# Seven block products for eight in the first feed-forward part of a two-block transformer kernel

## What was changed

FFN0 is done by `seven`, as the other four feed-forward parts are: chunks 0, 1, 2, 5 and 10 token tile by token tile, the chunks (3,4), (6,7) and (8,9) as pairs with seven block products for eight, everything unrolled. The functions `ffn`, `wide_part` and `load_ffn` go. The row g2 keeps its arithmetic, but its accumulator, its landing buffers and the finished row move to other places of the arena, it is loaded one block of 128x1024 at a time (two blocks before), and its two spreading products stand in and behind the third pair. GpSimd also issues FFN0's three adding DMAs, behind its work on g2.

```diff
@@ -51,14 +50,14 @@
 
 
 CONV, FFN0, FFN1, AB, FFN2, FFN3, FOX, FFN4 = range(8)
-SEVEN = (FFN1, FFN2, FFN3, FFN4)
+SEVEN = (FFN0, FFN1, FFN2, FFN3, FFN4)
 SEVEN_UNITS = 42
 UNITS = {CONV: 16, AB: 11, FOX: 16, **{s: SEVEN_UNITS for s in SEVEN}}
 BASE = {}
 _n = 0
 for _s in range(8):
     BASE[_s] = _n
-    _n += UNITS.get(_s, FFN_UNITS)
+    _n += UNITS[_s]
 TOTAL = _n
 
 
...
@@ -244,9 +242,8 @@
         conv_y = part(10272, CCT, SEQ)
         xnT = part(9248, KT, SEQ)
 
-        gate_rest = part(7616, 2, SEQ)
-        gate_s = part(8128, 2, SEQ)
-        up_rest = part(8640, 2, SEQ)
+        gate2_row = part(0, D)
+        gate2_acc = part(2048, D)
 
         alibi = part(0, SWA_HQ, 384)
         rep = part(3072, 4, CCT, REP_W)
...
@@ -705,7 +680,7 @@
             n += 16
             sp.dma_start(sinks[:, :], w["swa_sinks_2"].to_broadcast([P, SWA_HQ])).then_inc(misc_landed, 16)
             sp.dma_start(zf_raw[:, :, :], fox_in[:, :, 3 * D:3 * D + FOX_H]).then_inc(misc_landed, 16)
-            load_ffn(FFN0)
+            load_seven(FFN0)
             load_seven(FFN1)
             n = BASE[AB]
...
@@ -872,63 +832,6 @@
                         if quick and k == 1 and h == 0:
                             mm.then_inc(y_first, 1)
                 return mm
...
-                def wide_end(j):
-
-                    wide_part(n, 1, (0, 1), j).then_inc(gate_ps, 1)
-                    wide_part(n, 1, (2, 3), j).then_inc(w_used, 1)
-                    pe.wait_ge(hT_ok, NCH * f + j)
-                    down_part(n + 1, hT_hi, hT_lo, 0, 0, isinstance(j, int), False, j)
-                    down_part(n + 1, hT_hi, hT_lo, 0, 1, isinstance(j, int), False, j).then_inc(w_used, 1)
-
-                wide_part(n - 1, 0, (0, 1), 1)
-                pe.wait_ge(hid_done, 4 * f + 2)
-                wide_part(n - 1, 0, (2, 3), 1).then_inc(w_used, 1)
-                turn_hid(4)
-                wide_end(1)
-                with pe.Fori(2, NCH - 1) as i:
-                    pe.wait_ge(gate_sum, v - 1 + i)
-                    wide_part(n - 1, 0, (0, 1), i)
-                    pe.wait_ge(up_sum, v - 1 + i)
-                    wide_part(n - 1, 0, (2, 3), i).then_inc(w_used, 1)
-                    wide_end(i)
-
...
@@ -1030,6 +933,10 @@
                     pe.wait_ge(quad_out, 6 * i + 5)
                     seven_part(n + at[6], *block_of(1, 1), a, False)
 
+                def gate_row(h):
+
+                    pe.matmul(ps[:, 3, :], ones[:, :], gate2_acc[:, h * 512:(h + 1) * 512], start=True, stop=True).then_inc(ada_ps, 1)
+
                 first_units(s, (0, 1))
                 second_unit(s, 1)
 
...
@@ -1082,11 +989,22 @@
                         turn_pair(3, 1)
                     if i == 2:
                         down(33, 7)
+                        if s == FFN0:
+                            pe.wait_ge(ada_p_done, KT)
+                            gate_row(0)
 
                 pair(2, (28, 29, 31, 32, 34, 35, 36), 0, 2, 1, fill_third)
 
+                if s == FFN0:
+                    pe.wait_ge(ada_row_a, 3)
+                    gate_row(1)
                 pe.wait_ge(c_ok, 3 * pair_no(s, 2) + 1)
-                row_first(n + 37, (2, 3))
+                if s == FFN0:
+                    row_part(n + 37, 0, 0, (2, 3))
+                    pe.wait_ge(ada_row_a, 4)
+                    row_part(n + 37, 0, 1, (2, 3)).then_inc(w_used, 1)
+                else:
+                    row_first(n + 37, (2, 3))
                 pe.wait_ge(quad_hid, 2 * pair_no(s, 2) + 2)
                 turn_pair(1, 0)
...
-            def ffn(s):
-                f, n = ffn_index(s), BASE[s]
-                v = weight_count(n)
-
...
-                def wide(j):
-
-                    split(n + 2, j)
-                    act.wait_ge(gate_ps, WIDE * f + j)
-                    act.activation(gate_rest, ps[:, 2:4, SEQ:2 * SEQ], ACT.Copy).then_inc(gate_rest_ok, 1)
-                    act.wait_ge(gate_sum, WIDE * f + j)
-                    act.activation(sil, gate_s, ACT.Silu).then_inc(sil_wide, 1)
-                    act.wait_ge(w_used, v + 3 * j)
-                    act.activation(up_rest, ps[:, 0:2, SEQ:2 * SEQ], ACT.Copy).then_inc(up_rest_ok, 1)
-                    split(n + 3, j)
-                    act.wait_ge(hid_wide, WIDE * f + j)
-                    act.wait_ge(w_used, v + 1 + 3 * j)
-                    act.activation(hT_hi[:, :, :], hid, ACT.Copy).then_inc(hT_hi_ok, 1)
-                    split(n + 4, j)
-
-                act.wait_ge(gain_ok, 1)
-                gates(0)
...
@@ -1792,14 +1656,24 @@
 
                 def silu_first(p):
                     act.wait_ge(c_ok, 3 * pair_no(s, p) + 1)
-                    act.activation(s_1, s_1, ACT.Silu, scale=token_factor(s, 0)).then_inc(quad_out, 1)
+                    act.activation(s_1, s_1, ACT.Silu, scale=factor(0)).then_inc(quad_out, 1)
 
                 def silu_second(p, o, bank):
                     act.wait_ge(c_ok, 3 * pair_no(s, p) + 2)
                     act.wait_ge(w_used, n + o + 1)
-                    act.activation(u_3, ps[:, bank, :], ACT.Silu, scale=token_factor(s, 1)).then_inc(quad_out, 1)
-
-                act.wait_ge(x_rstd, 2 * x_event(s) + 2)
+                    act.activation(u_3, ps[:, bank, :], ACT.Silu, scale=factor(1)).then_inc(quad_out, 1)
+
+                def factor(t):
+                    return 1.0 if s == FFN0 else token_factor(s, t)
+
+                def gate_row(h):
+                    act.wait_ge(ada_ps, 4 + h)
+                    act.activation(gate2_row[:, h * 512:(h + 1) * 512], ps[:, 3, :], ACT.Copy).then_inc(ada_row_a, 1)
+
+                if s == FFN0:
+                    act.wait_ge(gain_ok, 1)
+                else:
+                    act.wait_ge(x_rstd, 2 * x_event(s) + 2)
                 gates(0, (0, 1))
                 hi(3, 4)
                 turned(0, 4)
...
@@ -1851,9 +1725,14 @@
                 hi(34)
                 silu_first(2)
                 copy(32, 0, u_2)
+                if s == FFN0:
+                    gate_row(0)
                 hi(35, 36)
                 copy(34, 0, u_3)
-                hi(37, 38)
+                hi(37)
+                if s == FFN0:
+                    gate_row(1)
+                hi(38)
                 silu_second(2, 36, 0)
                 hi(39)
...
@@ -2228,7 +2107,7 @@
                     dve.wait_ge(ada_row_a, 4)
                 if b <= FFN0:
                     dve.wait_ge(w_used if t else y_tok0, weight_count(y_unit(b)) if t else b + 1)
-                    dve.tensor_tensor(tmp[:, t, :], output(t), rows[:, 2 if b else 1, :], ALU.mult).then_inc(t_done, 1)
+                    dve.tensor_tensor(tmp[:, t, :], output(t), gate2_row if b else rows[:, 1, :], ALU.mult).then_inc(t_done, 1)
                     scale = 1.0
                 else:
                     e = 2 * (b - FFN1) + t
...
-                def wide(j):
-
-                    dve.wait_ge(gate_rest_ok, WIDE * f + j)
-                    dve.tensor_tensor(gate_s, ps[:, 2:4, 0:SEQ], gate_rest, ALU.add).then_inc(gate_sum, 1)
-                    split(n + 2, j)
-                    dve.wait_ge(hT_ok, NCH * f + j)
-                    dve.wait_ge(up_rest_ok, WIDE * f + j)
-                    dve.tensor_tensor(hid, ps[:, 0:2, 0:SEQ], up_rest, ALU.add).then_inc(up_sum, 1)
-                    dve.wait_ge(up_sum, WIDE * f + j)
-                    dve.wait_ge(sil_wide, WIDE * f + j)
-                    dve.tensor_tensor(hid, hid, sil, ALU.mult).then_inc(hid_wide, 1)
-                    split(n + 3, j)
-                    dve.wait_ge(hT_hi_ok, NCH * f + 1 + j)
-                    dve.tensor_tensor(hT_lo[:, :, :], hid, hT_hi[:, :, :].bitcast(F32), ALU.subtract).then_inc(hT_ok, 1)
-                    split(n + 4, j)
-
...
@@ -2453,8 +2291,9 @@
                     dve.scalar_tensor_tensor(h, h, -1.0, v, ALU.mult, ALU.mult).then_inc(quad_hid, 1)
 
                 c = 2 * x_event(s)
-                dve.scalar_tensor_tensor(stat[:, 0, EPS_Y:EPS_Y + 2], stat[:, 1, c:c + 2], EPS, stat[:, 1, c:c + 2],
-                                         ALU.mult, ALU.mult).then_inc(eps_y_ok, 1)
+                if s != FFN0:
+                    dve.scalar_tensor_tensor(stat[:, 0, EPS_Y:EPS_Y + 2], stat[:, 1, c:c + 2], EPS, stat[:, 1, c:c + 2],
+                                             ALU.mult, ALU.mult).then_inc(eps_y_ok, 1)
                 hidden(0, (0, 1))
...
@@ -2919,32 +2758,38 @@
 
 
...
+            def gate2_slot(k):
+                return part((k % 2) * D, D)
+
+            def load_gate2(k):
+                pool.dma_start(gate2_slot(k), ada_w[:, k, GATE2 * D:(GATE2 + 1) * D]).then_inc(ada_p_landed[k % 2], 16)
+
+            def gate2_chunk(k):
+                pool.wait_ge(ada_p_landed[k % 2], 16 * (ADA_CH // 2 + k // 2 + 1))
+                link(pool.tensor_scalar(gate2_slot(k), gate2_slot(k), cond[:, k:k + 1], None, ALU.mult))
```

(161 more changed lines are left out.)

## What the kernel has to compute

```python
def swiglu(h, w_in, w_out):
    gate, up = jnp.split(h @ w_in, 2, axis=-1)
    return (jax.nn.silu(gate) * up) @ w_out
...
        sh1, sc1, g1, sh2, sc2, g2 = ada_terms(cond_lat, ada_w[i], ada_b[i])
...
        x = x + g1 * yl
        x = x + g2 * swiglu(modulate(rmsnorm(x, norm2_g[i]), sh2, sc2), ffn_w_in[i], ffn_w_out[i])
```

## Where the time went without the edit

| | before |
|---|---|
| time, median of 3 runs | 1273.91 us (1272.44 to 1274.1) |
| the profiled execution's own time | 1274.0 us |
| its span in the trace | 1272.3 us |
| TensorE matmul busy | 1254.9 us (99%) |
| VectorE busy | 971.4 us (76%) |
| ScalarE busy | 743.1 us (58%) |
| GpSimd busy | 154.3 us (12%) |
| granted TensorE clock | 0.998 of full speed |
| DMA moved | 265.51 MB, mean 209 GB/s |

### Its profile

The page is one execution under the profiler, slowest core; times in us unless marked ns, Lnnn a source line. Parts: engine busy times, 40 slices in busy tenths (PEclk is TensorE's granted clock), DMA queues, the critical chain, the costliest instruction groups (busy, mean ns, idle before and its releaser), DMA issues. The chain is left out here.

```text
span 1272.3 us, 17142 instructions
## 1 busy us (share of the span) xinstructions
PE 1254.9 (99%) x6759; PEld 1032.7 (81%) x6759; DVE 971.4 (76%) x989; ACT 743.1 (58%) x922; POOL 154.3 (12%) x132
## 2 busy tenths in 40 slices
PE   8999999999999999999999999999999999999998
PEld 7887788888778888877788887888888887788886
DVE  4487786554799896766898887897976687898895
ACT  4344555444756665756755676565667655755663
POOL 3000099000393000020000000000000200000000
PEclk9999999999999999999999999999999999999999
DMA  9997386556387665572668475865763544578562
GB/s 333 361 402 251 132 281 228 186 188 215 114 291 251 204 189 189 188 206 67 221 211 266 164 214 165 308 206 181 216 200 131 168 149 133 183 247 265 199 171 78
DMA packets 154299, 265.51 MB, mean 209 GB/s; under 512 B 9528, under 2 KB 94836, under 8 KB 152692
## 3 DMA queue, kind: packets, MB, share of 16 engines
q1 hardware_dynamic: 149504, 243.28, 55.9%
q0 software_dynamic: 4352, 21.06, 6.6%
q10 hardware_dynamic: 372, 0.19, 0.1%
HBM read 248.73 MB, written 1.05 MB: 196 GB/s over the span
## 5 line engine op out<-in xcount | busy, mean ns | idle before, releaser
L2172 DVE TENSOR_TENSOR w_lo<-raw,w_hi 128x2048 fp32r<-128x2048 f32 x147 | 340.9, 2324 | 71.7 <-ACT w_hi L1560 71.4
L1560 ACT ACTIVATE w_hi<-raw 128x2048 fp32r<-128x2048 f32 x147 | 280.1, 1910 | 66.2 <-PE ps L763 30.9
L761 PE MATMUL ps<-xT_pair,w_hi 128*128 128x256 f32 x368 | 108.3, 294 | 0.2 <-DVE xT_pair L2561 0.2
L762 PE MATMUL ps<-xT_pair,w_hi 128*128 128x256 f32 x368 | 104.8, 285 | 0.0
L763 PE MATMUL ps<-xT_pair,w_lo 128*128 128x256 f32 x368 | 104.7, 284 | 0.0
L939 PE MATMUL ps<-w_hi,xT_pair 128*128 128x512 f32 x256 | 101.2, 395 | 0.0
L940 PE MATMUL ps<-w_hi,xT_pair 128*128 128x512 f32 x256 | 99.8, 390 | 0.0
L2172 DVE TENSOR_TENSOR w_lo<-arena,w_hi 128x2048 fp32r<-128x2048 f32 x36 | 82.3, 2285 | 10.5 <-ACT w_hi L1756 10.5
L2998 POOL DMA_DIRECT2D arena<-arena x8 | 7.0, 870 | 632.7 <-DVE tmp L2417 632.7
L761 PEld LDWEIGHTS ps<-xT_pair,w_hi 128*128 128x128 f32 x368 | 71.0, 193 | 13.9 <-issue 12.3
L1756 ACT ACTIVATE w_hi<-arena 128x2048 fp32r<-128x2048 f32 x36 | 68.8, 1912 | 19.7 <-PE ps L999 12.9
(11 more groups left out here) (347 smaller groups left out, 2819.4 us busy)
## 6 DMA issues: line engine op xcount, KB each, us to landing
raw<-in_ffn_w_down SPq DMA_DIRECT2D x88, 512.0 KB, 4.5
arena<-in_ffn_w_up SPq DMA_DIRECT2D x48, 512.0 KB, 5.6
raw<-in_ffn_w_in SPq DMA_DIRECT2D x44, 512.0 KB, 4.6
raw<-in_ffn_w_gate SPq DMA_DIRECT2D x40, 512.0 KB, 3.9
raw<-in_ffn_w_up SPq DMA_DIRECT2D x40, 512.0 KB, 5.0
raw<-in_conv_w_in SPq DMA_DIRECT2D x24, 512.0 KB, 9.4
arena<-in_ffn_w_gate SPq DMA_DIRECT2D x24, 512.0 KB, 4.6
rows<-in_ffn_w_gate SPq DMA_DIRECT2D x24, 512.0 KB, 6.2
```

The source lines that it names most:

```text
L761: pe.matmul(o, a_hi, b_lo, start=first, stop=False, skip_group_check=True)
L762: pe.matmul(o, a_hi, b_hi, start=False, stop=False, skip_group_check=True)
L1560: act.activation(w_hi[:, slot_of(n), :], raw[:, raw_slot(n), :], ACT.Copy).then_inc(hi_ready, 1)
L2172: dve.tensor_tensor(w_lo[:, slot_of(n), :], source(n), w_hi[:, slot_of(n), :].bitcast(F32), ALU.subtract).then_inc(raw_done, 1)
```

## Measured

The kernel now needs 0.59% more time.

| | before | after |
|---|---|---|
| time, median of 6 runs each | 1273.43 us (1272.44 to 1274.1) | 1280.74 us (1279.69 to 1281.74) |
| ratio | | 1.0059, 95% interval 1.0046 to 1.0072 |
| span of the profiled execution | 1272.3 us | 1279.2 us |
| FFN0, first matmul to the first transposes of FFN1 | 186.4 us | 193.3 us |
| FFN1, from there to the first transposes of the next stage | 182.3 us | 182.3 us |

The kernel became 7.3 us slower. The whole difference lies in FFN0, whose length grew by 6.9 us (326.67 - 140.24 = 186.4; 333.83 - 140.54 = 193.3). FFN1 and the stages ahead of FFN0 and behind FFN1 did not change by more than 0.3 us.

The account below looks back on a forecast made before the run. TensorE was taken to bound FFN0: FFN1's 180.1 us for 186.5 saves 6.4 us, less 2.0 for the gate rows leaves 4.4. Forecast 1269.4 us, 4.5 us or 0.35% less, range 1266.8 to 1272.8 us.

Parts of the forecast that it names:

- The saving by the new form: In FFN0: the new form takes FFN1's 180.1 us for 186.5, 6.4 us less; after the gate rows 4.4 us remain.
- the two gate rows: In FFN0, beyond FFN1's work: two rows of about 1 us each that stay, 2.0 us taken off the saving.
- waits of the usual size are in the sum: In FFN0: FFN1's 180.1 us already hold 2.1 us of TensorE waiting, so no further waits were added.
- The strongest way to the other side: Early FFN0: GpSimd's 62.9 us of arithmetic slow VectorE, TensorE waits 8 us or more, end about 1277 us; slower: chance 0.06.
- VectorE with less to do than in FFN1: In FFN0: VectorE need not finish x of the stage before, as in FFN1; may give back some tenths.
- The adding DMA only a few microseconds late: In FFN0: GpSimd ends g2 at about 222 us, the first adding DMA is due at 220.4 us; little lateness.

## Looking back

### Why the prediction was wrong

The prediction was 1269.4 us, 0.35% faster; measured were 1280.74 us, 0.59% slower.

The main cause of the slower time: while FFN0 runs, GpSimd makes eight additions of 128x1024 for the row g2, and each holds up a 2048-column operation of VectorE with two SBUF inputs by 1.6 to 2.2 us where it meets one. In the new form VectorE has no room for that, so TensorE waits for split weights, and behind the waits its clock is low for a while. With these eight additions alone left out the kernel took 1267.4 us, 5.7 us below the kernel before and 13.4 us below the change.

- **The saving by the new form: right, and a little small.** The prediction took FFN1's length, added 2.0 us for the two gate rows and came to FFN0 4.4 us shorter. With the additions left out FFN0 took 180.4 us against 186.4 before, 6.0 us shorter. The difference to the forecast is about the 2.1 us of waits that came along with FFN1's length: TensorE was idle only 0.4 us there. Nothing in the new form itself is slow.
- **The step that failed: waits of the usual size are in the sum.** It rested on FFN1, where TensorE waited only 2.1 us with GpSimd busy 53.2 us beside it, and on a stretch of 50.4 us in which GpSimd was busy 47.6 us and TensorE 49.2. Busy time was taken as the measure of the disturbance. But GpSimd does multiplications of 384 columns and selections there, in FFN0 additions and multiplications of 1024 columns. The same run of VectorE's operations, from the sums of x to the third transposed chunk, took 30.8 us in FFN1 and 41.3 us in FFN0; in FFN0 it took 31.5 us with the additions left out and 30.0 us with all of GpSimd's arithmetic moved behind it. In place of 2.1 us TensorE waited 9.5 us in FFN0 (7.24, 1.09, 0.97 and 0.20). Against the kernel without additions FFN0 was 12.9 us longer (193.3 - 180.4), which turns the saving of 6.0 us into the loss of 6.9: 9.4 us of that is more idle time, and the other 3.5 us are matmuls that took longer, as those behind the long wait, 0.42 us apart for 0.23 with the granted clock at 0.67 over 200 to 205 us.
- **The strongest way to the other side was the right mechanism.** It named GpSimd's arithmetic slowing VectorE, a wait of 8 us or more and 1277 us as the end; 9.5 us of waits and 1280.7 us came. It left out what the slow clock adds, and it was given far too small a chance.
- **VectorE with less to do than in FFN1: true of the work, and no help.** Without the additions VectorE was busy 152.1 us in FFN0, a little under FFN1's 154.3. With them it was busy 167.2 us, since the time for which an operation is held up counts as busy.
- **The adding DMA only a few microseconds late: missed, without cost.** GpSimd ended the g2 work at 228 us, 6 us later than before, since its multiplications were also stretched; the first adding DMA then still waited 6.1 us for VectorE and went out at 234.5 us, 14 us behind the forecast's 220.4. TensorE had no wait between 221 and 301 us.

The trace of the kernel before already held the effect. There, too, a split that overlapped an addition took longer and ended 2.1 us after it, as the timelines of VectorE and of GpSimd show:

```profile
179.87 3.91 DVE L2172 TENSOR_TENSOR w_lo<-raw,w_hi 128x2048 fp32r<-128x2048 f32 x1
```

```profile
179.22 2.42 POOL L2934 TENSOR_TENSOR arena<-arena 128x1024 f32<-128x1024 f32 x1
```

It cost nothing there: VectorE was busy only 54.5 of the 72 us between 150 and 222 us, and TensorE 72.0. With the change VectorE was busy 67.7 us of the same window and TensorE 62.7.

```profile
150.00:222.00 72.00, 72.00 (x383) 61.77 (x382) 54.54 (x35) 36.22 (x33) 61.44 (x22) 1.00 0.73 251
```

Three other edits of the changed kernel bound the cause. With the multiplications left out and the additions kept it took 1281.4 us, so GpSimd's shorter time (39.0 us in FFN0 for 73.8) did not help: the additions only came closer together. With the whole g2 work begun about 40 us later it took 1279.6 us: the wait of 7.2 us went, but 4.1 and 2.2 us came where the additions now fell, and FFN0's matmuls took 5.1 us longer than without the additions. With the awaited split moved forward on VectorE it took 1280.9 us, and the wait stood at the next value that VectorE owed.

This fits the Trainium skill, page "SBUF — State Buffer", sections "Who interferes with whom" and "Summary: rules for kernel authors": a VectorE instruction with two SBUF inputs contends with a GpSimd instruction that reads SBUF, and the one that comes second is held until the first is through. The trace agrees for the additions: the held operations, up to 4.50 us for 2.28, ended 2.14 to 2.16 us after the addition, and those with a PSUM input stayed at 0.68 us. For the multiplications it does not show this: under a profiled span of 6.07 us (175.06 to 181.13) one two-input operation of VectorE took its usual 2.28 us and the next was held 0.8 us. Why a multiplication holds VectorE for so short a time stays open.

### What to carry to other kernels

When a change fills up an engine, look first at what its own operations cost while other engines run: compare the shortest and the longest duration of one shape in the trace. A neighbour's disturbance is not measured by its busy time but by kind, size and number of its operations (eight additions here were worth 13 us), and slack that hid it before is spent by the very change that adds work. Moving such work in time gave nothing here (1279.6 for 1280.7 us), as the other place had no room either (VectorE busy 40.1 of 41.0 us); doing it on another engine or in another form was not tried.

### What the runs showed of the hardware

- An addition of GpSimd over 1024 columns added up to 2.2 us to a VectorE operation of 2048 columns with two SBUF inputs (2.28 to 4.50 us), which then ended 2.14 to 2.16 us after the addition; a multiplication of the same size by one value per partition added 0.8 us (2.28 to 3.12 us). A VectorE operation with one input in PSUM was not held (0.68 us under an addition).
- It goes both ways: GpSimd's multiplications took 2.9 us at the shortest and up to 6.9 us beside VectorE's two-input operations back to back.
- After TensorE's wait of 7.2 us, which ended at 198.75 us, the granted clock was 0.67 of full over 200 to 205 us, with matmuls 0.42 us apart. In the kernel with the later g2 work a wait of 2.2 us ended at 275.03 us, and the clock was 0.83 over the 10 us round it (270 to 280 us).
